# Decoder trunk on eight cores: the next tile's norm moved between the q and g activations, chunk states scaled on ScalarE in place of a second decayed q, and GpSimd's work in another order

### What does this kernel compute?

```python
def step(state, inp):                       # one chunk of 64 tokens
    q_, k_, v_, lf = inp
    b = jnp.cumsum(lf, axis=2)
    scores = jnp.einsum('bhtk,bhsk,bhtsk->bhts', q_, k_, decay)   # decay = exp(b_t - b_s), causal
    o_intra = jnp.einsum('bhts,bhsv->bhtv', scores, v_)
    o_inter = jnp.einsum('bhtk,bhkv->bhtv', q_ * jnp.exp(b), state)
    k_dec = k_ * jnp.exp(b_last - b)
    state = jnp.exp(b_last)[..., None] * state + jnp.einsum('bhsk,bhsv->bhkv', k_dec, v_)
    return state, o_intra + o_inter
# pooling: p minus its causal trailing means over 2, 4, 8 and 16 tokens, one width per channel group
# mixed = concat(rmsnorm(o) * gain * silu(g), pooled @ w_pool); x = x + mixed @ w_out
```

### Which lines change?

The squares of the next tile go through a ring of up to four buffers instead of two. The eight sum matmuls of the next tile's norm stand two behind each q projection instead of one behind each q and g projection, and ScalarE takes their inverse root (`rs`) between the q and the g activations; VectorE's norm multiplies stand ahead of and behind the gating of the second pair. `q2` is gone: ScalarE writes the state once for each 64-token chunk, scaled by that chunk's exponential, and PE multiplies it with `qe` in two matmuls of 64 columns instead of one of 128. All v copies are ScalarE's. The output blocks use four PSUM banks (3 to 6) instead of seven. GpSimd takes the window sums of the next tile, groups 0 to 2, around the two `kd` multiplies, then the squares, then group 3. The residual additions stand in other places between VectorE's work, and the pooling weights are loaded later, into another buffer.

```diff
-        q2 = view(24, 4096, BF16, "p (h t) -> p h t", h=4)
-        sq = [view(80.5 + i, 1024, BF16) for i in range(2)]
+        sq = [view(o, 1024, BF16) for o in (80.5, 81.5, 24, 25)]
-        sbf = xview(12, 2048, BF16, "p (h n c) -> p h n c", h=2, n=4)
+        smid = xview(12, 4096, BF16, "p (h c v) -> p h c v", h=2, c=8)
+        def sq_ring(n):
+            return 4 if NI["m1"] <= NI[n] <= NI["F1"] else 2
 pe_prog:
-                    "OUT": [3, 4, 5, 6, 0, 1, 2], "L2": [2], "LO": [2, 3, 4, 5, 6], "S0": [0, 1], "S": [0, 1, 2, 3],
+                    "OUT": [5, 6, 3, 4], "L2": [2], "LO": [2, 3, 4, 5, 6], "S0": [0, 1], "S": [0, 1, 2, 3],
...
-                        pe.wait_ge(s_sbf, st_n(m, h, n))
-                        ins = pe.matmul(bank[ob[hh]][:, lo:lo + 128], sbf[:, hh, n, :], q2[:, h, lo:lo + 128],
-                                        start=False, stop=True)
+                        for j in range(2):
+                            at = lo + 64 * j
+                            pe.wait_ge(s_smid, smid_n(m, h, 2 * n + j))
+                            ins = pe.matmul(bank[ob[hh]][:, at:at + 64], smid[:, hh, 2 * n + j, :], qe[:, h, at:at + 64],
+                                            start=False, stop=(j == 1))
...
+                for h in range(4):
+                    if back and h == 2:
+                        kd_T(4 + m, 1, "G")
+                        scores(m, 2, "G")
+                        scores(m, 3, "G")
+                    head("q", h)
+                    sums(nxt, 2 * h)
+                    sums(nxt, 2 * h + 1)
                 if back:
                     updates(m, 1)
                 head("g", 0)
-                sums(nxt, 4)
                 head("g", 1)
-                sums(nxt, 5)
                 if back:
                     chain(m, 1)
                     o_sums(m, 0)
 act_prog:
-                    a.copy(sbf[:, hh, n, :], Sst[:, n % 2, h, :]).then_inc(s_sbf, 1)
+                    for c in (2 * n, 2 * n + 1):
+                        a.activation(out=smid[:, hh, c, :], in_=Sst[:, n % 2, h, :], func=AF.Copy,
+                                     scale=hv[:, p, 8 * hh + c:8 * hh + c + 1]).then_inc(s_smid, 1)
...
                 silu_q(i, 2)
                 silu_q(i, 3)
+                rs(nxt)
                 silu_g(i, 0)
                 if back:
-                    for n in range(1, 4):
-                        states_bf(m, 1, n)
+                    mid_states(m, 1, 1)
                 silu_g(i, 1)
                 if back:
+                    mid_states(m, 1, 2)
+                    mid_states(m, 1, 3)
                     o_square(m, 1)
                 silu_g(i, 2)
                 silu_g(i, 3)
-                rs(nxt)
+                ln_f(T, 0)
                 copy_v(T, 0)
-                ln_f(T, 0)
-                copy_v(T, 2)
+                copy_v(T, 1)
                 if back:
                     o_rms(m)
+                copy_v(T, 2)
+                copy_v(T, 3)
                 if i < 3:
                     copy_p(i + 1)
 dve_prog:
-                    o_gate(m, 1)
...
-                copy_v(T, 1)
                 norm(nxt, src, hT[(i + 1) % 2], range(4))
-                copy_v(T, 3)
+                if back:
+                    o_gate(m, 1)
                 norm(nxt, src, hT[(i + 1) % 2], range(4, 8))
...
                 r(0)
-                r(1)
                 mult_qe(i, 0)
                 mult_qe(i, 1)
                 mult_ke(i, 0)
+                r(1)
+                mult_x(i, 0)
                 r(2)
-                mult_q2(i, 0)
-                mult_x(i, 0)
-                r(3)
                 scan(i, 2)
                 scan(i, 3)
-                r(4)
+                r(3)
                 extract(i, 1)
                 sub(i, 1)
-                r(5)
-                r(6)
+                r(4, 5)
                 mult_qe(i, 2)
                 mult_qe(i, 3)
                 mult_ke(i, 1)
+                r(6)
+                mult_x(i, 1)
                 r(7)
-                mult_q2(i, 1)
-                mult_x(i, 1)
 pool_prog:
+            p.wait_ge(vo_out, 16)
+            squares("m1", xt[:, MSLOT[1]], loaded(MSLOT[1], 2))
...
+            heads_in(0)
+            for g in range(4):
+                window(0, g)
             for i in range(4):
-                if i:
-                    kd_of(i - 1, 1)
-                if i < 3:
-                    squares(f"m{i + 1}", xt[:, MSLOT[i + 1]], loaded(MSLOT[i + 1], (2, 3, 3)[i]))
-                else:
-                    squares("X0", xa(0), after_resid(0))
...
-                windows(i)
-                kd_of(i, 0)
+                if i < 3:
+                    heads_in(i + 1)
+                    window(i + 1, 0)
+                    kd_of(i, 0)
+                    window(i + 1, 1)
+                    window(i + 1, 2)
+                    kd_of(i, 1)
+                    if i < 2:
+                        squares(f"m{i + 2}", xt[:, MSLOT[i + 2]], loaded(MSLOT[i + 2], 3))
+                    else:
+                        squares("X0", xa(0), after_resid(0))
+                    window(i + 1, 3)
+                else:
+                    kd_of(3, 0)
...
+                    kd_of(3, 1)
```

More of the change, by code:

```diff
@@ L165, in build_program, with sq_at, sq_free @@
         lbi = [small[:, 12 + h:13 + h] for h in range(4)]
+        def sq_at(n, kc):
+            return sq[kc % sq_ring(n)]
+        def sq_ring(n):
+            return 4 if NI["m1"] <= NI[n] <= NI["F1"] else 2
+        def sq_free(n, kc):
+            i, r = 8 * NI[n] + kc, sq_ring(n)
+            if n == "F2" and kc < 2:
+                r = 4
+            if n == "m1" and kc < 2:
+                r = 2
+            return i - r + 1
         def gcol(n, kc):
@@ L319, in sums @@
                     pe.wait_ge(s_sq, 8 * NI[n] + kc + 1)
[L320 removed]
+                pe.matmul(bank[NB][:, 0:w], ones[:], sq_at(n, kc)[:, 0:w], start=(kc == 0), stop=(kc == 7)).then_inc(s_sum, 1)
             def proj(key, name, read, w, c0, src):
@@ L336, in v_proj @@
                 w = in_w(IN_V)
-                b = take(("v", T, n), name, ((s_vd if n % 2 else s_va), 2 * T + n // 2 + 1))
+                b = take(("v", T, n), name, (s_v, 4 * T + n + 1))
                 for kc in range(8):
@@ L762, in copy_v @@
                     wait_full(("ob", T - 5, 3))
-                a.copy(vtok[:, n, :], bank[b]).then_inc(s_va, 1)
+                a.copy(vtok[:, n, :], bank[b]).then_inc(s_v, 1)
             def kdT_copy(T, p):
@@ L794, in act_prog @@
                     a.activation(out=pv[:, 4 + 2 * p:6 + 2 * p], in_=pv[:, 2 * p:2 * p + 2], func=AF.Exp).then_inc(s_exs, 1)
-                copy_v(T, 0)
-                copy_v(T, 2)
+                for n in range(4):
+                    copy_v(T, n)
             b = wait_full(("halo",))
@@ L845, in states_bf @@
                         a.wait_ge(s_stp, 12 + h + 1)
-                    if n == 0 and (m or p):
-                        pm, pp = (m, 0) if p else (m - 1, 1)
-                        wait_full(("ob", pm, 2 * pp + hh))
-                    a.copy(sbf[:, hh, n, :], Sst[:, n % 2, h, :]).then_inc(s_sbf, 1)
+                    if n == 0:
+                        a.wait_ge(s_exs, 2 * (4 + m) + p + 1)
+                        if m or p:
+                            pm, pp = (m, 0) if p else (m - 1, 1)
+                            wait_full(("ob", pm, 2 * pp + hh))
+                    for c in (2 * n, 2 * n + 1):
+                        a.activation(out=smid[:, hh, c, :], in_=Sst[:, n % 2, h, :], func=AF.Copy,
+                                     scale=hv[:, p, 8 * hh + c:8 * hh + c + 1]).then_inc(s_smid, 1)
             def o_square(m, p):
@@ L917, in act_prog @@
                     kdT_copy(4 + m, 1)
-                    states_bf(m, 1, 0)
+                    mid_states(m, 1, 0)
                 silu_q(i, 2)
                 silu_q(i, 3)
+                rs(nxt)
                 silu_g(i, 0)
                 if back:
-                    for n in range(1, 4):
-                        states_bf(m, 1, n)
+                    mid_states(m, 1, 1)
                 silu_g(i, 1)
                 if back:
+                    mid_states(m, 1, 2)
+                    mid_states(m, 1, 3)
                     o_square(m, 1)
@@ L1271, in dve_prog, with r @@
                 x = xt[:, MSLOT[m]] if back else None
-                def r(dc):
+                def r(*dcs):
                     if back:
-                        resid(("out", m, dc), x, dc)
-                copy_v(T, 1)
+                        for dc in dcs:
+                            resid(("out", m, dc), x, dc)
                 if i:
@@ L1481, in pool_prog, with done, heads_in @@
             step = [0]
[L1483 to L1486, removed]
+            def done(ins):
+                step[0] += 1
+                ins.then_inc(s_pw, 1)
+            def heads_in(m):
                 for g in range(4):
```

(27 more changed lines are left out.)

92 lines of the change are left out of this document (31 added, 61 removed).

### What does the profiler show before the change?

The page is one execution under the profiler, slowest core; times in us unless marked ns, Lnnn a source line. Parts: engine busy times, 40 slices in busy tenths (PEclk is TensorE's granted clock), DMA queues, the critical chain, the costliest instruction groups (busy, mean ns, idle before and its releaser), DMA issues.

```text
span 1159.8 us, 17190 instructions; the slowest of 8 cores (1158.3 to 1159.8 us)
## 1 busy us (share of the span) xinstructions
PE 986.5 (85%) x4800; PEld 459.6 (40%) x4800; DVE 471.9 (41%) x724; ACT 387.5 (33%) x738; POOL 401.1 (35%) x421
## 2 busy tenths in 40 slices
PE   1867798828979878686999999999999999999983
PEld 0333373314434333242444444444444444444431
DVE  2565543453673855944344433311111111122344
ACT  1454443333535335244555511211111111112322
POOL 5522221742825527420321255433333333322200
PEclk9988898959989979777999999999999999999986
DMA  9996709400040022200520365001800400000113
GB/s 214 255 195 142 107 31 235 75 0 1 16 129 3 1 71 75 37 1 1 113 33 2 56 107 93 1 1 17 130 1 1 74 1 1 1 1 1 74 73 145
DMA packets 14629, 72.93 MB, mean 63 GB/s; under 512 B 2512, under 2 KB 2640, under 8 KB 9936
## 3 DMA queue, kind: packets, MB, share of 16 engines
q0 software_dynamic: 4896, 32.70, 17.9%
q1 hardware_dynamic: 9648, 39.13, 10.6%
HBM read 89.85 MB, written 14.68 MB: 90 GB/s over the span
## 4 chain that ended last, share of the span: by engine, by line
PE 66%; DVE 11%; issue 9%; POOL 6%; ACT 5%; DMA 1%; DVEq 0%; SPq 0%; ACTq 0%; POOLq 0%
PE psum L325 27%; PE psum L676 19%; PE psum L610 5%; POOL sb_scr L1504 3%; PE psum L320 3%; PE psum L628 3%; DVE sb_scr L1056 3%; PE psum L536 2%; DVE sb_xt L1056 2%; PE psum L413 1%; DMA sb_icnt<-icnt 1%; POOL sb_scr L1434 1%; PE psum L339 1%; ACT sb_scr L952 1%; DVE sb_scr L1246 1%
## 5 line engine op out<-in xcount | busy, mean ns | idle before, releaser
L325 PE MATMUL psum<-sb_scr,sb_wreg 128*128 128x512 bf16 x1312 | 310.4, 389 | 27.0 <-DVE sb_scr L1056 10.7
L1190 DVE TENSOR_TENSOR sb_xt<-sb_xt,psum 128x512 f32<-128x512 f32 x192 | 130.0, 685 | 347.1 <-PE psum L676 296.9
L1434 POOL TENSOR_TENSOR sb_scr<-sb_xt 128x512 bf16<-128x512 f32 (+1 forms) x136 | 143.7, 1069 | 344.6 <-PE psum L320 304.4
L1583 POOL TENSOR_TENSOR sb_scr<-sb_scr 128x512 bf16<-128x512 f32 x128 | 132.3, 1039 | 242.8 <-ACT sb_scr L1020 242.8
L325 PEld LDWEIGHTS psum<-sb_scr,sb_wreg 128*128 128x128 bf16 x1312 | 128.7, 100 | 189.2 <-issue 47.5
L1020 ACT ACTIVATE sb_scr<-psum 128x512 f32<-128x512 f32 x128 | 76.4, 597 | 341.0 <-PE psum L325 319.8
L676 PE MATMUL psum<-sb_scr,sb_wreg 128*128 128x512 bf16 x768 | 172.3, 383 | 0.0
L1056 DVE SCALAR_TENSOR_TENSOR sb_scr<-sb_xt,sb_gains,psum 128x512 bf16<-128x512 f32 x128 | 86.7, 742 | 70.1 <-ACT psum L736 70.1
L676 PEld LDWEIGHTS psum<-sb_scr,sb_wreg 128*128 128x128 bf16 x768 | 75.8, 99 | 92.4 <-issue 4.1
L320 PE MATMUL psum<-sb_scr,sb_ones 128*128 128x512 bf16 (+1 forms) x168 | 64.6, 397 | 38.7 <-POOL sb_scr L1434 24.9
L610 PE MATMUL psum<-sb_wreg,sb_scr 128*128 128x512 bf16 x256 | 64.9, 412 | 0.0
(11 more groups left out here) (133 smaller groups left out, 1016.7 us busy)
## 6 DMA issues: line engine op xcount, KB each, us to landing
sb_wreg<-w_ff POOLq DMA_DIRECT2D x12, 1024.0 KB, 13.5
sb_xt<-xp SPq DMA_DIRECT2D x16, 512.0 KB, 12.3
sb_xt<-x SPq DMA_DIRECT2D x16, 512.0 KB, 14.5
y<-sb_xt SPq DMA_DIRECT2D x16, 512.0 KB, 2.9
sb_wreg<-w_in POOLq DMA_DIRECT2D x5, 1024.0 KB, 15.2
sb_scr<-w_ff POOLq DMA_DIRECT2D x4, 1024.0 KB, 16.4
sb_wreg<-w_xk POOLq DMA_DIRECT2D x2, 1024.0 KB, 27.7
sb_scr<-w_xv POOLq DMA_DIRECT2D x2, 1024.0 KB, 24.6
```

The costliest lines, as they stand in the source:

```text
L325: ins = pe.matmul(bank[b], w[:, kc, c0:c0 + 128], src[:, kc, :], start=(kc == 0), stop=(kc == 7))
L1190: v.tensor_tensor(x[:, dc, :], x[:, dc, :], bank[b], ALU.add).then_inc(s_res, 1)
L1434: p.tensor_tensor(sq[kc % 2][:, 0:w], src[:, kc, :], src[:, kc, :], ALU.mult).then_inc(s_sq, 1)
L1583: p.tensor_tensor(uT[c % 2][:, fc, :], r, r, ALU.mult).then_inc(s_u, 1)
```

### How fast was the old version?

| what | value |
|---|---|
| median of 3 runs | 1162.42 us (1161.57 to 1162.54) |
| profiled execution, its own time | 1161.53 us |
| span of the profiled execution, slowest core | 1159.8 us |
| busy PE / DVE / ACT / POOL | 986.5 / 471.9 / 387.5 / 401.1 us |
| mean granted TensorE clock of that core | 0.93 of full |
| stretch 215 to 490 us (the four bodies): granted clock by stretches of 30 to 35 us | 0.79, 0.79, 1.00, 0.85, 0.98, 1.00, 0.77, 1.00, 0.79 |
| share of the chain that ended last: PE / DVE / issue / POOL / ACT | 66 / 11 / 9 / 6 / 5% |

### What happened to the run time?

New time over old: 1.0228, so slower.

The changed kernel took 1188.47 us (median of 4 runs, 1188.39 to 1189.44), against 1162.25 us for the kernel before: a ratio of 1.0228 (95% interval 1.0211 to 1.0246), 26 us slower. The forecast was 1157.5 us.

A forecast was written before the change was run, and what follows sets the result against it. Bound: the chain around the four mixing bodies, not one engine. Gains of 2 us each in bodies 1 and 2, 1.5 each in 0 and 3, less 2 in attention overlap: 4 + 3 - 2 = 5 us, 1157.5 us (1147 to 1169).

The forecast's parts named there:

- Step 1: Last pooling copy at a body's end no longer waits for GpSimd's old window work: 3.5 us gained in bodies 1 and 2 each.
- Step 2: Later load of the pooling weights: the prediction had no term for it.
- Step 3: VectorE's second decayed q goes: 1.7 us gained for each of two pairs, 3.4 us a body.
- Step 4: Extra state scalings and table loads earlier in a body: 1 us first chain, 3.5 second, 0.4 extra matmuls lost.
- the first chain: TensorE's first chain in a body, with ScalarE's extra state operations: 1 us lost.
- the second chain: TensorE's second chain waits for state scalings that follow the second added table load: 3.5 us lost.
- The step from v to p: Last two v copies stand behind the output norm's 1.87 us passes; later pooling projection gives back part of 3.5 us.
- The overlap with attention: Attention overlap, where no table wait hides the extra scalings: 2 us lost.
- Step 5: State scalings behind two table loads stall the second chain 3 us more per body: about 1169 us; chance of slower 0.32.

### Why was the prediction wrong?

**The main cause.** The kernel was forecast 5 us faster and came out 26 us slower. Two parts that looked like mere housekeeping make up most of it. GpSimd's new order costs about 13 us in the changed kernel: with the old order put back the changed kernel took 1175.2 us instead of 1188.5, and with the pooling weights loaded early as well the same edit took it from 1178.9 to 1165.1 us. The late load of the pooling weights costs about 10 us: loading them early gave 1178.9 us. With both put back the kernel takes 1165.1 us, 0.3% above the kernel before (ratio 1.0027, 0.9996 to 1.0057). All the other parts together are in these 0.3%; the copies of v, the four output banks and the places of the residual additions had no run of their own. The state scaling and the moved norm, on which the prediction spent its words, nearly cancel: alone in the kernel before they give +3.3 and -3.0 us.

**Step 1, the lifted GpSimd wait: this step failed.** The forecast took 3.5 us a body as gained in bodies 1 and 2 since the last pooling copy would no longer wait for old window sums. The wait was real, 5.6 us in each of the two bodies, and GpSimd's new order does lift it: alone in the kernel before it brought the cores whose clock was not lowered from about 1159 to about 1152 us, which is about the forecast's 3.5 us twice. But the norm's earlier place lifts the same wait. With the norm moved alone and GpSimd in its old order the wait was gone and the kernel took 1159.5 us, and it was gone in the changed kernel with the old order as well. So the new order had nothing left to gain there, and its own costs, which the forecast put at nothing, were left.

The window sums were not gone, they had moved. I had looked at what they released before and not at what they wait for and run beside at their new place. In bodies 1 and 2 the sums of the next tile need a buffer that is read until the end of the output blocks two tiles back. GpSimd idled 44.85 us at that wait in body 2 with the multiply that decays k (kd) queued behind it, and PE waited 7.2 us for kd. In body 0 nothing holds them, and they run beside VectorE's multiplies: a pair of scans took 4.01 us instead of 2.33, a pair of q multiplies 2.55 instead of 1.42, the k multiply 2.28 instead of 1.22. Body 1 began 6.8 us later for it, over half of the 11.0 us that the order had cost when the recurrence was done (both with the weights loaded early). In the ends of bodies 1 and 2 the second pair was slowed in the same way.

Moving kd alone ahead of the window sum gave 1188.97 us, no gain: the wait for kd vanished, and PE then waited 5.4 us for VectorE's masked scores, and the window sums still slowed VectorE's second pair (k multiply 2.28 us, with the old order 1.22). The Trainium skill says in "GPSIMD Engine Reference", section "1. Specifications", that GpSimd's access to SBUF is shared with VectorE and contends with VectorE instructions that have two SBUF inputs. The trace agrees: the long operations that were slowed all have two SBUF inputs, while the residual additions, with one input in PSUM, have a mean of 685 ns in both kernels, and one beside the kd multiply at 433.1 us took 0.68.

**Step 2, not priced: the late load.** The description of the change had the sentence that the pooling weights are loaded later, into another buffer, and the sum had no term for it. The load now waits for a 2 MB spill that reads the same region, ScalarE scales the weights before its first pooling copy, and PE's first projection waited 9.0 us for that copy. Of the 11.7 us by which body 1 began sooner with the early load, 9.6 us were left at the end.

**Step 3, the q2 multiply (VectorE's second decayed q, which is gone): right, and larger than said.** I counted 3.4 us a body. (A body's end runs from the next tile's p projection to the first state update of the next body, its front is the part ahead of that.) In the kernel before, the scaling of the states on ScalarE alone shortened the ends of bodies 1 and 2 by 4.4 and 5.2 us. In the changed kernel these ends are only 1.1 and 3.9 us shorter; in every kernel with the new order as it stands they last 37 to 39 us, with q2 or without. With the old order they fall to 34.4 and 35.1 us.

**Step 4, the cost in the front: right in kind, half in size.** I counted 1 us for the first chain, 3.5 us for the second and 0.4 us for matmuls, 4.9 us a body. The fronts of bodies 1, 2 and 3 grew by 9.3, 11.2 and 4.9 us. In body 2 the way to the q projections took 1.3 us more, as counted, and the second chain 4.9 us more; there PE went at the pace of ScalarE's scalings, 0.58 us for each head and 128 tokens. The terms that were missing: the q projections, 2.3 us more, and the last g projections, 1.9 us more. Over these the granted clock was 0.87 and 0.64 of full where it had been 1.00; each time PE had waited in a chain just before (in the kernel before it waited 0.74 us in the first chain too, and the clock stayed at 1.00). The q stretch also holds four more of the eight sum matmuls, which the first g projections gave up (0.4 us less). The step from v to p, where the last two copies of v now stand behind the output norm, took 1.2 us more. The overlap with attention was counted at 2 us lost, and the stretch behind body 3 took 5.8 us more. Even with order and load put back the fronts are 10.4, 11.9 and 7.6 us longer than before. That this kernel comes out near the old time is no merit of the sum: its fronts cost 29.9 us, where 14.7 us were counted, and body 1 begins 10.3 us sooner, where 1.5 us were counted, so two errors cancel in part.

**Step 5, the strongest way to the other side.** It was named as a longer stall of the second chain behind the two table loads, 3 us a body more than counted, with 1169 us. In body 2 the chain's stall was 1.4 us more than counted. The moved norm that brings those loads was a gain on the whole. "ScalarE: Activation LUTs" in the Trainium skill, section "What ACT_TABLE_LOAD costs", gives about 1283 ns for a load, and the trace agrees (1.28 us); their size was not the mistake.

**What stays open.** Why the same order is a gain of 7 us in the kernel before, makes no difference beside the moved norm, and costs 13 us in the changed kernel is shown only in its first half, by the wait that the norm lifts as well. In the kernel before, with or without the moved norm, the new order did not lengthen the bodies as a whole. The ends of bodies 1 and 2 were 37 to 39 us with it there, too, against 37 to 42 us without it. The reading that fits is that the new order keeps an end at about 38 us, which costs only where the state scaling would have brought it to 34 or 35 us. It is no hard floor: with the first kd multiply moved ahead of the window sum the end of body 2 took 35.7 us, and the next front took back most of it. The state scaling with the new order and without the moved norm was not run, nor the new order with the copies of v or the four output banks, so this is argued and not shown. Nor is it explained why body 0, 2.1 us slower with the new order alone and 7.1 us slower beside the moved norm, did not cost those kernels more than it did, while 6.8 us of it are the largest part of the cost in the changed kernel.

### What carries over to other kernels?

When an engine's work is moved, price it at its new place: what it waits for there, what is queued behind it, and which engine works beside it on the same memory. And where two parts of a change lift the same wait, count it once: 5.6 us that the moved norm had lifted could not be gained again by GpSimd's order. A window of buffers (two, here) decides how early work can be taken, and an in-order queue turns a harmless wait into one for everything behind it. And go through the side effects of a new buffer layout, loads above all, as carefully as through the arithmetic: one 256 KB load moved behind a spill cost as much as any term in the sum.

### What did the runs show of the hardware that was not expected?

- Long VectorE operations with both inputs in SBUF took 1.7 to 1.9 times as long while GpSimd streamed f32 tiles (scans 4.01 against 2.33 us a pair, the k multiply 2.28 against 1.22 us), and one beside the kd multiply 3 times (2.20 against 0.69 us). I had counted only the second kind. Which engine pays differs: the f32 subtraction at 247.10 us with the early load, two SBUF inputs, took its 1.22 us as with the old order, and it was GpSimd's three adds beginning beside it that took 4.25 us, where three such adds in body 2 of the run with the old order took 3.46.
- A chain can cost PE far more than the waits that the profile names. The second chain had 1.6 us of them (1.04 and 0.53 us) and took 4.9 us more than before, at ScalarE's pace; the stretch of 6.4 us of steady work behind it ran at a granted clock of 0.64, where the kernel before had 4.4 us at 1.00.
- Taking away a visible wait of 7.2 us in each of two bodies was worth nothing (1188.97 against 1188.47 us), since PE then waited 5.4 us in each for VectorE's masked scores.
